# A decoder layer's scan computed in quarters inside its projection stage

### Which function is being tuned?

```python
xn = rms_norm(x, w["norm_mix"])
(hq, hf, hi, hg, su, nq, kc, ...) = jnp.split(xn @ w["w_in"], IN_OFFSETS, axis=-1)

def s5_layer(u, a_re, a_im, log_dt, b_re, b_im, c_re, c_im, d, w_glu, h0_re, h0_im):
    ug = uf.reshape(B, T, S5_GROUPS, S5_GROUP)
    step = jnp.exp(log_dt.astype(F32))[:, None]
    mag = jnp.exp(a_re * step)
    ab_re, ab_im = mag * jnp.cos(a_im * step), mag * jnp.sin(a_im * step)
    ...
    x_re = jnp.einsum("gpn,btgn->btgp", bb_re, ug)
    x_im = jnp.einsum("gpn,btgn->btgp", bb_im, ug)
    # h_t = ab * h_(t-1) + x_t, complex, for every group and each of its 64 states
    ...
    y = jnp.einsum("gnp,btgp->btgn", c_re, h_re) - jnp.einsum("gnp,btgp->btgn", c_im, h_im)
    y = jax.nn.gelu(y.reshape(B, T, S5_WIDTH) + d * uf)
    y = y * jax.nn.sigmoid(y @ w_glu)
```

### Which lines change?

`norm_project_stage` becomes `project_stage`, `s5_state_stage` goes away, and the projection stage computes the scan as well.

- The token-major chunks come first, the feature chunks behind them. The first five tiles run side by side, block k after block k. Five PSUM banks hold tiles, three the scan's pieces.
- The scan is computed in four quarters of eight groups. `scan_pieces(n)`, called behind token tile n, puts the pieces of quarter q at fixed distances from tile 12 + 10q: weight transposes and impulse at -4 and -3, input transposes at 0, 1 and 2, inputs at 4 and 5, outputs at 9 and 10, back transposes at 11 and 12. The very last one comes behind the first feature chunk.
- VectorE computes the step, sine and powers ahead of the variance, normalises, builds the tables of quarter 0, and then goes in turn through sums, next tables, rows, rotation and scan of each quarter. It copies no token tile and splits no token weights any more.
- ScalarE copies the token tiles, in a ring of six, and rounds the token weights; GpSimd takes the subtraction of these weights (`weights_lo`) and the regrouping of the rows; SyncE stores the tiles, loads a quarter's rows at distance -2, spreads its taps, and stores its rows at 13.
- At the head, three small loads of parameters stand ahead of `x_t`, five tables behind the token weights, and the first feature weights load behind tile 46.

The core of the diff (the old stage's removal and parts that only move are left out):

```diff
@@ sync
+            for dst, src in ((par[:, ARE], a_re), (par[:, AIM], a_im), (par[:, LDT], log_dt)):
+                sp.dma_start(dst, src).then_inc(S["par_in"], 16)
             for k in range(KD):
                 sp.dma_start(x[:, k], x_t[:, k]).then_inc(x_in[k], 16)
...
+            for n in range(NT * NTL):
...
+                sp.wait_ge(t_copied, n + 1)
+                sp.dma_start(tok_out[t0:t0 + tn, c * TOK_CHUNK:(c + 1) * TOK_CHUNK], stage_t[0:tn, n % RING]).then_inc(t_out[n % RING], 16)
+                if (q := quarter_at(n, -2)) is not None:
+                    load_rows(q)
+                    spread_taps(q)
+                if (q := quarter_at(n, 13)) is not None:
+                    store_rows(q)
@@ gpsimd
+            weights_lo(0)
+            weights_lo(1)
+            for q in range(NQ):
+                regroup(q)
+                weights_lo(q + 2)
@@ tensor
+            def impulse(q, x):
+                pe.wait_ge(S["ca_set"], q + 1)
...
+            def inputs(q, x):
+                pe.wait_ge(S["wt_copied"], 2 * q + 2)
+                pe.wait_ge(S["u_copied"], 3 * q + 3)
...
+                    if x == 1:
+                        pe.wait_ge(S["x_copied"], 4 * q + c + 1)
...
+            def outputs(q, x):
+                pe.wait_ge(S["h_set"], q + 1)
+                pe.wait_ge(S["toep_in"], 16 * SC * (q + 1))
...
+            for k in range(KD):
+                pe.wait_ge(x_split, k + 1)
+                for n in range(5):
+                    last = tile(n, k)
...
+            for n in range(5, NT * NTL):
+                if n % NTL == 0:
+                    pe.wait_ge(wt_split, n // NTL + 1)
+                pe.wait_ge(t_copied, n - 4)
+                for k in range(KD):
+                    last = tile(n, k)
+                last.then_inc(t_mm, 1)
+                scan_pieces(n)
...
+            pe.wait_ge(t_copied, NT * NTL - 1)
+            chunk(0, 0)
+            scan_pieces(NT * NTL)
@@ vector
+            input_table(0)
+            output_table(0)
+            turns_begin(0)
+            for q in range(NQ):
+                if q >= 1:
+                    y_sums(q - 1, 1)
+                else:
+                    turns_end(q)
+                if q + 1 < NQ:
+                    input_table(q + 1)
+                if q >= 1:
+                    rows_back(q - 1, 0)
+                if q + 1 < NQ:
+                    output_table(q + 1)
+                if q >= 1:
+                    rows_back(q - 1, 1)
+                    turns_end(q)
+                scan(q)
+                if q + 1 < NQ:
+                    turns_begin(q + 1)
+                y_sums(q, 0)
@@ build_program
-    s5_state_stage(nc, tok, i["s5_a_re"], i["s5_a_im"], i["s5_log_dt"], i["s5_b"], i["s5_c"], i["s5_d"], i["s5_h0"], i["ident"],
-                   s5_rows, o["s5_p"], o["s5_s"])
```

More of the change, by code:

```diff
@@ L106, in norm_project_stage @@
         t_mm, t_copied = sem("t_mm"), sem("t_copied")
-        t_out = [sem(f"t_out{i}") for i in range(4)]
+        t_out = [sem(f"t_out{i}") for i in range(RING)]
+        S = {n: sem("s_" + n) for n in
+             ("par_in tab_in rows_in grouped u_tr u_copied step_set exp_in exp_done sin_in sin_done w_set wt_tr wt_copied ca_set k_mm k_copied toep_zero toep_in "
+              "x_mm x_copied h_set y_mm y_sum gelu y_tr y_copied stored h_stored").split()}
         NF = w_feat.shape[0]
@@ L110, in norm_project_stage, with quarter_at, quarter @@
         tiles = TILES
+        NTL = len(tiles)
         TH = THIRDS[0][1]
+        ARE, AIM, LDT, STEP, MAG, COS, SIN, MAG8, TT, R_, N_, A_, B_, C_, D_, E_, ZR, ZI, DEN, CS8, SN8 = range(21)
+        p = lambda i: par[:, i]
+        def quarter_at(n, offset):
+            q, r = divmod(n - FIRST - offset, PERIOD)
+            return q if r == 0 and 0 <= q < NQ else None
+        def quarter(q):
+            return slice(QP * q, QP * (q + 1))
         block = ctx.enter_context(nc.Block())
@@ new lines, in turn_weights @@
+            def turn_weights(q, x):
+                pe.wait_ge(S["w_set"], q + 1)
+                if x == 0 and q >= 1:
+                    pe.wait_ge(S["x_copied"], 4 * q)
+                if x == 1:
+                    pe.wait_ge(S["wt_copied"], 2 * q + 1)
+                for k in range(4):
+                    last = pe.transpose(ps[:, 3, k * P:(k + 1) * P], w_b[:, k % 2, 2 * x + k // 2], ident[:])
+                last.then_inc(S["wt_tr"], 1)
+            def impulse(q, x):
+                pe.wait_ge(S["ca_set"], q + 1)
+                if x == 0 and q >= 1:
+                    pe.wait_ge(S["x_copied"], 4 * q - 1)
+                if x == 1:
+                    pe.wait_ge(S["k_copied"], 2 * q + 1)
+                r = slice(NST * x, NST * x + NST)
+                for k in range(QP):
+                    for c in range(2):
+                        last = pe.matmul(ps[0:GW, 6, k * P:(k + 1) * P], bb[r, c, QP * q + k], ca[r, q % 2, c, k, 0:P], start=(c == 0), stop=(c == 1))
+                last.then_inc(S["k_mm"], 1)
@@ new lines, in turn_back @@
+            def turn_back(q, x):
+                pe.wait_ge(S["gelu"], 2 * q + x + 1)
+                if x == 0:
+                    pe.wait_ge(S["y_sum"], 4 * q + 4)
+                else:
+                    pe.wait_ge(S["y_copied"], 4 * q + 2)
+                for k in range(4):
+                    pe.transpose(ps[:, 7, k * P:(k + 1) * P], u[:, q % 2, 4 * x + k, 0:NCH], ident[:])
+                    last = pe.transpose(ps[0:SB, 6, k * P:(k + 1) * P], u[:, q % 2, 4 * x + k, NCH:NCA], ident[:])
+                last.then_inc(S["y_tr"], 1)
@@ new lines, in scan_pieces @@
+            def scan_pieces(n):
+                for x in range(3):
+                    if (q := quarter_at(n, x)) is not None:
+                        turn_inputs(q, x)
+                for x in range(2):
+                    if (q := quarter_at(n, 4 + x)) is not None:
+                        inputs(q, x)
+                    if (q := quarter_at(n, 9 + x)) is not None:
+                        outputs(q, x)
+                    if (q := quarter_at(n, 11 + x)) is not None:
+                        turn_back(q, x)
+                    if (q := quarter_at(n, x - 4)) is not None:
+                        turn_weights(q, x)
+                        impulse(q, x)
@@ L180, in _, with square @@
                     chunk(i, s)
[L181 to L191, removed]
         @block.scalar
         def _(act):
-            for k in range(KD):
+            def square(k):
                 act.wait_ge(x_in[k], 16)
```

737 lines of the change are left out of this document (393 added, 344 removed).

### What does the profiler show before the change?

How to read it: one execution, slowest core, us unless ns; L and a number is a source line. 1 busy time by engine, 2 the same in 40 slices (tenths; PEclk the granted TensorE clock), 3 DMA queues, 4 the chain that set the end, 5 groups by cost and what they waited for, 6 DMA issues and landing times. The chain is left out here.

```text
span 3393.3 us, 46398 instructions
## 1 busy us (share of the span) xinstructions
PE 2923.4 (86%) x17162; PEld 2651.2 (78%) x17162; DVE 1316.6 (39%) x2833; ACT 818.4 (24%) x1529; POOL 424.0 (12%) x610
## 2 busy tenths in 40 slices
PE   7999989999599885958998933858996999999999
PEld 6999988898477672637887823638996999999998
DVE  4112143445257533526555568324534222112121
ACT  3100011101134432424455410013212221011110
POOL 0011122121133216730000000000003000000000
PEclk8999989999789997988789755579998999999999
DMA  3212122322457427741011011044320112311122
GB/s 139 91 64 83 63 98 100 103 77 88 136 167 208 125 65 215 211 113 51 23 45 45 4 39 14 2 164 154 145 87 35 44 46 73 108 57 43 43 95 85
DMA packets 185292, 301.13 MB, mean 89 GB/s; under 512 B 44967, under 2 KB 134598, under 8 KB 183902
## 3 DMA queue, kind: packets, MB, share of 16 engines
q1 hardware_dynamic: 153562, 212.95, 20.4%
q0 software_dynamic: 23760, 73.73, 6.2%
q10 hardware_dynamic: 7820, 12.55, 1.0%
HBM read 231.66 MB, written 71.03 MB: 89 GB/s over the span
## 5 line engine op out<-in xcount | busy, mean ns | idle before, releaser
L2437 PE MATMUL tr_ps<-tr_act_in_r,tr_w_hi 128*128 128x364 f32 (+1 forms) x2496 | 487.8, 331 | 0.0
L2437 PEld LDWEIGHTS tr_ps<-tr_act_in_r,tr_w_hi 128*128 128x128 f32 x2496 | 428.9, 190 | 0.0
L2437 PE MATMUL tr_ps<-tr_wide_r,tr_w_hi 128*128 128x364 f32 (+1 forms) x1632 | 317.6, 330 | 0.0
L2437 PE MATMUL tr_ps<-tr_act_in_r,tr_w_r 128*128 128x364 f32 (+1 forms) x1248 | 279.0, 332 | 30.4 <-POOL tr_act_in_r L2418 23.1
L2437 PEld LDWEIGHTS tr_ps<-tr_wide_r,tr_w_hi 128*128 128x128 f32 x1632 | 279.1, 189 | 0.0
L2437 PEld LDWEIGHTS tr_ps<-tr_act_in_r,tr_w_r 128*128 128x128 f32 x1248 | 218.3, 190 | 33.8 <-issue 24.6
L2588 DVE TENSOR_TENSOR tr_w_r<-tr_w,tr_w_hi 128x1024 fp32r<-128x1024 f32 (+2 forms) x76 | 103.7, 1366 | 331.2 <-ACT tr_w_hi L2510 331.1
L54 PE MATMUL hg_ps<-tokens_hi,hg_gw_r 128*128 128x364 f32 (+1 forms) x576 | 196.0, 340 | 29.3 <-POOL hg_gw_r L1652 20.3
L56 PE MATMUL hg_ps<-tokens_hi,hg_gw_hi 128*128 128x364 f32 (+1 forms) x576 | 192.0, 333 | 0.0
L55 PE MATMUL hg_ps<-tokens_r,hg_gw_hi 128*128 128x364 f32 (+1 forms) x576 | 191.6, 333 | 0.0
L2437 PE MATMUL tr_ps<-tr_wide_r,tr_w_r 128*128 128x364 f32 (+1 forms) x816 | 181.0, 330 | 10.9 <-DVE tr_w_r L2588 10.9
(11 more groups left out here) (514 smaller groups left out, 5446.8 us busy)
## 6 DMA issues: line engine op xcount, KB each, us to landing
cc_pages<-cache_in SPq DMA_DIRECT2D x256, 128.0 KB, 3.3
tr_w<-w_gate_up_in SPq DMA_DIRECT2D x44, 512.0 KB, 3.3
sa_v_pages<-cache_in POOLq DMA_DIRECT2D x256, 64.0 KB, 2.4
sa_k_pages<-cache_in SPq DMA_DIRECT2D x256, 64.0 KB, 2.3
proj_feat<-hg_g_stage POOLq DMA_DIRECT2D x24, 544.0 KB, 3.8
tr_act_in<-proj_feat SPq DMA_DIRECT2D x24, 544.0 KB, 5.1
hg_gw<-w_gates_in SPq DMA_DIRECT2D x24, 512.0 KB
tr_w<-w_down_in SPq DMA_DIRECT2D x16, 704.0 KB, 4.0
```

The source lines that it names most:

```text
L2437: last = pe.matmul(ps[:, 3 * bs + c, 0:z - a], wp, xp[:, k, a:z], start=(k == 0 and n == 0), stop=(k == len(tiles) - 1 and n == 2))
```

### How fast was the old version?

| | |
|---|---|
| median of 3 runs | 3384.04 us (3380.08 to 3391.2) |
| profiled execution | 3394.74 us, its span 3393.3 us |
| TensorE busy | 2923.4 us (86%), mean granted clock 0.896 |
| VectorE, ScalarE, GpSimd busy | 1316.6 (39%), 818.4 (24%), 424.0 us (12%) |
| first part of the projection, feature chunks | 39.2 to 187.2 us |
| second part, token-major chunks | 188.6 to 418.9 us |
| scan stage, from its first load to the next stage's | 1964.26 to 2218.45 us |

### Did it help?

Change in run time: -5.2%.

The changed kernel takes 3216.0 us (median of 4 runs, 3202.3 to 3221.4) against 3387.6: a ratio of 0.948, with an interval of 0.945 to 0.952. It was forecast at 3206, in a range of 3186 to 3252. The profiled execution has a span of 3219.9 us, 173.4 less than before.

The account below looks back on a forecast made before the run. TensorE was taken to bound the projection, and a chain of TensorE and VectorE steps in turn the scan stage. The terms sum to -178.3: 3394.7 to 3216.4 us profiled, 3206 on the median's scale; range 3186 to 3252.

Parts of the forecast that it names:

- A: Old scan stage between attention and gated unit: everything between the two stages' first loads leaves, -254.2 us.
- B: Scan pieces between token tiles in TensorE's full queue: +69.3 us, from halved old durations, at full clock.
- C: Changes of kind, fp32r matmuls following fp32 pieces: 0.11 us more behind each of 35 tiles, +3.9 us.
- D: Head of the projection: three small loads and GpSimd's weight split holding VectorE's first normalising step, +3.0 us.
- E: First chunk: five tiles side by side leave no feeding gaps for TensorE, -2.3 us; cold start stays.
- F: First impulse, behind tile 8: TensorE waits for VectorE's table `ca_set`, +2.0 us.
- G: Steady state and tail of the projection: VectorE's chain keeps up with 2.5 us left, 0 in all.
- The first: Rival: VectorE comes late in every quarter through GpSimd's later splits, +31 us, 3237; chance 0.15.
- The second: Rival: the clock falls in the eight output pieces, each costing 3.9 us more, +31, 3237; chance 0.15.
- The third: Rival: the scan's transposes run at the lower clock level, +19.8 us, 3226; chance 0.04.
- The fourth: Rival: an output record costs 0.062 us, as an input record at full clock, -19, 3187; chance 0.09.
- The fifth: Rival: small matmuls between tiles keep TensorE at the lower level through the token part, +300 us, 3506; chance 0.03.

Follow-up runs that it names:

- e6: Token chunks first with the moved copies, stores and splits, but the scan in its old stage; span 3384.8 us, 8.5 less than the kernel before.
- e4: Changed kernel with each piece's 128x128 input transposes ahead of its 8x8 ones, instead of in pairs; all input transposes took 7.8 us in place of 12.6.
- e1: Changed kernel with ScalarE rounding the first token weights ahead of the root instead of behind it; first product at 38.3, not 41.7, stage ended 1.7 us earlier.
- e10: The changed kernel unedited, executed a second time; 3218.5 us, ratio 0.951 to the kernel before.
- e7: Changed kernel with 16 needless VectorE products, some 12.2 us, ahead of the states' semaphore in each quarter; stage ended 44.0 us later.
- e5: Changed kernel with successive impulse products adding to different PSUM banks, still reading the same half of the partitions; impulses took 14.8 us, unchanged.
- e2: Changed kernel with output and impulse products alternating between partition halves, each impulse half in its own bank; 3186.3 us, stage ended 23.2 earlier.
- e8: Changed kernel with both output pieces of a quarter joined in one place, at distance 10; stage ended 15.8 us later.

### Why the prediction held, step by step

In the profiled executions, forecast against measured:

| step | forecast | measured |
|---|---|---|
| A, stage gone | -254.2 | -255.3 |
| B, pieces | +69.3 | +81.1 |
| C, changes of kind | +3.9 | +3.9 |
| D, head | +3.0 | +2.5 |
| E, first chunk | -2.3 | -4.4 |
| F, first impulse | +2.0 | 0 |
| G, waits; tail | 0 | +0.9; -2.0 |
| sum | -178.3 | -173.4 |

The median was 10 over the forecast. Half of that is the sum, which is off by 4.9; the other half is that the profiled execution lay 5.4 over its median, where the one before lay 10.7 over. Within the sum, B and the wait of G cost 12.7 more than set, and the other steps together 7.7 less. That these partly cancel is luck.

- **A** is the one large term, and the two loads' distance was its right measure; e6, which keeps the old stage, has it at 253.0. That forecast and measurement agree to 1.1 us is luck, as the rest of the program varies by 18.
- **B** is the step that was mis-sized, by 11.8. I halved durations as if all of them were taken at a granted clock of 0.50 and would follow it. Back transposes, the one kind taken at 1.00, cost 6.7 for 7.0. Of the others, an impulse record went from 0.167 at 0.50 to 0.115 at 1.00, not to 0.083 (14.8 for 10.7), in the same order of products: the doubled clock took 0.052 off it, not half. Input pairs cost 0.41 for 0.30 (12.6 for 9.6), through the change of shape that e4 takes away; outputs cost 34.2 for 30.9, inputs 8.6 for 7.9. Weight transposes cost 4.2 for 3.2: the second half of the row that I halved, from 2021.2 to 2023.8, had already run at 1.00.
- **C**: pieces stand behind 34 of the tiles; the 35th stretch is behind the first feature chunk. Of the tiles' extra 7.3, 2.6 are the cold start (the first matmuls, at a granted clock of 0.50) and 0.9 the wait, which leaves some 3.9 or 0.11 for each, as in the earlier trace rows.
- **D**: the first product came at 41.7 against 39.3. GpSimd's hold is the one named, 2.2 us of it as e1 shows; it takes the place of the weight splits that VectorE lost. The rest is a later reciprocal (28.53 against 26.06): 1.4 are the three loads, and about 1 comes and goes, since in eight traces with this head the reciprocal starts between 27.2 and 28.7. In e10 the first product came at 40.5, so D was 1.2 there.
- **E**: cold start and feeding cost 7.0 in the feature chunks before (149.4 less 142.4) and 2.6 in the first tiles now. I had left the cold start at 3.0 and forgot the gap of 1.2 ahead of the first token tile.
- **F**: GpSimd's second split did hold VectorE, 6.5 us at 59.34, in the middle of the chain that I had named, but the chain without it was some 6 us shorter than set: its table was ready at about 81.2 with the hold, where I had 80.6 without, and TensorE came at 83.2.
- **G** held: covers of about 8 us in three quarters and 3.5 in the last, more than the 2.5 that I had read off.
- **Rivals.** The first did not happen; e7 shows what late states cost, not that GpSimd could make them late. The second happens now and then: in none of the eight pieces of either trace of the unedited change, in one piece each of e1 and e5. Those that fell cost about 3 us with their tile, so the executions without a trace can hold a few. The third is refuted: back transposes pace at 0.11 a record at a granted clock of 1.00. In the kernel before, too, the granted clock rose from 0.50 to 1.00 at 2021.2, when TensorE had run only weight transposes since 2017.4 and stood idle for 16.2 us before. There the Trainium skill (TensorE: Matmul & The Clock Gate, Part 4: PE-mode transpose) differs, and the measurement decides. The fourth did not happen: an output record took 0.178, and 0.108 in e2's order, where it asked for 0.062. The fifth did not show. The row that spoke against it, the window at 461.2, is less than I read in it: its 36 small fp32 matmuls are 36 records, two for each matmul, in one stretch of 4.3 us.

### What carries over to other kernels?

Price work that moves into a full TensorE queue by its own records at the clock it will have there, not by halving; where only slow records exist, take a neighbour's record of the same shape at full clock (the back transposes, priced so, came within 0.3 us). Then look at the order within the piece: products that read half the partitions should take turns between the halves, each half in a bank of its own, and instructions of one shape should stand together. That took another 26 us off the pieces here without moving any work. Keep a few us of cover at each hand-over, since each stall of 4.4 to 8.7 us in e7 cost about 5 more in clock.

### What did the runs show of the hardware that was not expected?

- The fp32 products over 64 partitions ran twice as fast when neighbours alternated between the halves (impulse records 0.115 to 0.058, state products 0.165 to 0.08), with the same operands; other PSUM columns and banks alone made no difference (e5).
- The granted clock fell from 1.00 to 0.50 inside stretches of small fp32 products in which TensorE was busy without a gap: about 2.3 us into one output piece of e1 and one of e5, and in two of the four joined ones (e8).
- Transposes alone came with its rise: in the kernel before it went from 0.50 to 1.00 at 2021.2, with nothing but weight transposes on TensorE since 2017.4 and 16.2 us of idling ahead of them.
